# Identity products in TensorE's waits, and 128-column weight loads for 16-column products, in a two-layer hybrid decoder step

### What does this kernel compute?

```python
def even_layer(x, ...):                 # D = 1024
    proj = rmsnorm(x, norm_mix) @ w_in                      # 1024 x 2464
    o_a = attention over 2048 cached and the new tokens     # 8 heads
    # RWKV-7, per token: S = S*w + (S a) b^T + v k^T ; y = S r
    y, S = rwkv7_scan(r, decay, k, v, -kk, kk * a, S0)      # 8 heads, state 64 x 64, S0 per sample
    x = x + concat(o_a, norm(y) * g) @ w_out
    return x + swiglu(rmsnorm(x, norm_ffn), ffn_gu, ffn_down)   # 2816 wide

def odd_layer(x, ...):
    q, k, v, g, xa = split(rmsnorm(x, norm_mix) @ w_in)     # xa: 16 columns, the gate's low rank
    log_a = log_sigmoid(xa @ a2 + ab) / 16
    o, S = gla_chunked(q, k, v, log_a, S0)                  # 4 heads, state 128 x 256
    x = x + (norm(o) * silu(g)) @ w_out
    return x + moe(rmsnorm(x, norm_ffn))                    # 8 experts, 3584 wide, 352 MB of weights
```

### What does the change do?

A helper issues products of the 128x128 identity with itself into a bank that is then free or overwritten; nobody reads the result. It is called at the input transposes (5 and 5), around the key sums that stand beside attention (4 and 2), in the RWKV scan ahead of the first row products and between the samples' state products (3, and 2 ahead of each odd head, eleven in all), ahead of the even output projection (14), at the end of the odd projection (3), and in the GLA output's transposes (4, 8 and 4). In the odd projection the tile of 16 columns loads 128 columns of the piece as weights and writes 128 rows, of which 16 are read.

```diff
+        def keep_busy(t, bank, n):
+            for _ in range(n):
+                t.matmul(ps[bank][:, 0:P], C("ident"), C("ident"), start=True, stop=True)
+
         def projection(name, w_dram, pieces, outs, src, norm=None):
...
                                 mm.then_inc(turned, 1)
+                            keep_busy(t, 6, 5)
                             t.wait_ge(rows_in.sem, 16 * (len(VEC) - 1))
                             t.transpose(ps[5][:, 0:NVEC], vrow[0:NVEC, :], C("ident", NVEC, 0, NVEC)).then_inc(vec_full, 1)
+                            keep_busy(t, 6, 5)
...
                             if b == NB - 1:
                                 for n in range(6):
                                     low_rank(n)
+                                t.wait_ge(lo_act, 1)
+                                keep_busy(t, LOW_BANK[6], 4)
                                 key_sums()
+                                keep_busy(t, LOW_BANK[6], 2)
                                 for n in range(6, 8):
                                     low_rank(n)
...
                             mm.then_inc(n_full, 1)
+                        keep_busy(t, 7, 3)
                         for i in range(2):
                             for h in range(RH):
                                 for c in (2 * i, 2 * i + 1):
...
                             out = ps[h % 2][hs, pr * P:(pr + 1) * P].rearrange("p (a t) -> p a t", a=2)
+                            if h % 2:
+                                keep_busy(t, 7, 2)
                             for b in range(NB):
...
                         mm.then_inc(var_full, 1)
-
+                        t.wait_ge(n_dve, 2)
+                        keep_busy(t, 0, 14)
...
-                                if tile is None:
+                                if width == 16:
+                                    w_hi, w_lo = (x[:, piece % NSP, w * k + at:w * k + at + P] for x in (whi, wlo))
+                                    mm = product(t, bank[:, 0:TOK], w_hi, w_lo, xhi[:, k, :], xlo[:, k, :], k == 0, k == DC - 1)
+                                elif tile is None:
...
                                 mm.then_inc(rc_full, 1)
+                        t.wait_ge(*taken(len(outs) - 4))
+                        keep_busy(t, 4 + len(outs) % 4, 3)
...
                             mm.then_inc(t_full, 1)
+                        keep_busy(t, 2, 4)
                         t.wait_ge(os_act, 6)
                         for q in range(4):
                             mm = t.transpose(ps[1][:, q * P:(q + 1) * P], oS[2][:, q * P:(q + 1) * P], C("ident"))
                         mm.then_inc(t_full, 1)
+                        keep_busy(t, 2, 8)
                         update(0)
-
+                        keep_busy(t, 4, 4)
```

### Where does the old version spend its time?

How to read it: one execution, slowest core, us unless ns; L and a number is a source line. 1 busy time by engine, 2 the same in 40 slices (tenths; PEclk the granted TensorE clock), 3 DMA queues, 4 the chain that set the end, 5 groups by cost and what they waited for, 6 DMA issues and landing times.

```text
span 1725.5 us, 43353 instructions
## 1 busy us (share of the span) xinstructions
PE 1675.4 (97%) x19847; PEld 1123.8 (65%) x19847; DVE 647.5 (38%) x1200; ACT 332.3 (19%) x544; POOL 95.0 (6%) x145
## 2 busy tenths in 40 slices
PE   7999999989999999989999999999999999999997
PEld 6966777979999999968446354363553634536344
DVE  5537658568555348556421110100201002010023
ACT  3222334034333335433200000000000000000001
POOL 0027400000000000000000000000000000000100
PEclk9999999899999999999999999999999999999999
DMA  9243830045444435174999999999999999999995
GB/s 297 69 141 103 247 71 2 3 139 184 147 151 153 143 95 171 49 229 128 400 416 419 417 420 419 416 419 417 419 419 416 420 404 418 419 409 418 404 392 216
DMA packets 173914, 475.36 MB, mean 275 GB/s; under 512 B 31194, under 2 KB 116348, under 8 KB 142836
## 3 DMA queue, kind: packets, MB, share of 16 engines
q1 hardware_dynamic: 169630, 459.49, 69.9%
q0 software_dynamic: 3904, 13.05, 2.2%
q10 hardware_dynamic: 198, 0.05, 0.0%
HBM read 460.25 MB, written 15.44 MB: 276 GB/s over the span
## 4 chain that ended last, share of the span: by engine, by line
PE 51%; DMA 3%; SPq 1%; DVE 1%; ACT 0%; issue 0%; ACTq 0%
PE bank L2731 46%; DMA ring<-in_moe_w_gu 2%; DMA ring<-in_moe_w_down 1%; SPq L2394 1%; PE bank L333 1%; PE bank L334 1%; PE bank L335 1%; PE bank L2583 0%; PE bank L2665 0%; PE bank L2598 0%; PE bank L2658 0%; PE bank L2590 0%; PE bank L2602 0%; PE bank L2617 0%; PE bank L2696 0%
## 5 line engine op out<-in xcount | busy, mean ns | idle before, releaser
L2731 PE MATMUL bank<-ring,x 128*32 128x512 f32 (+1 forms) x6144 | 582.4, 539 | 0.4 <-DMA ring<-in_moe_w_gu 0.4
L2731 PEld LDWEIGHTS bank<-ring,x 128*32 128x32 f32 x6144 | 212.0, 110 | 343.3 <-issue 338.4
L2731 PE MATMUL bank<-ring,hid 128*32 128x256 f32 x5376 | 291.9, 379 | 0.7 <-DMA ring<-in_moe_w_down 0.7
L2731 PEld LDWEIGHTS bank<-ring,hid 128*32 128x32 f32 x5376 | 189.3, 110 | 103.4 <-issue 2.5
L333 PE MATMUL bank<-x_hi,w_hi 128*128 128x320 f32 (+1 forms) x488 | 152.5, 313 | 0.0
L334 PE MATMUL bank<-x_lo,w_hi 128*128 128x320 f32 (+1 forms) x488 | 151.4, 310 | 0.0
L335 PE MATMUL bank<-x_hi,w_lo 128*128 128x320 f32 (+1 forms) x488 | 151.4, 310 | 0.0
L2200 DVE TENSOR_TENSOR w_lo<-ring,w_hi 128x2048 fp32r<-128x2048 f32 (+2 forms) x51 | 112.5, 2208 | 96.9 <-ACT w_hi L2122 96.7
L3105 DVE TENSOR_TENSOR hrow<-sil,bank 128x512 f32<-128x512 f32 (+1 forms) x48 | 26.9, 616 | 296.5 <-PE bank L2731 296.4
L2122 ACT ACTIVATE w_hi<-ring 128x2048 fp32r<-128x2048 f32 (+2 forms) x51 | 94.1, 1848 | 128.2 <-PE bank L335 125.8
L2868 ACT ACTIVATE sil<-bank 128x512 f32<-128x512 f32 (+1 forms) x48 | 22.6, 544 | 442.2 <-PE bank L2731 442.2
(11 more groups left out here) (607 smaller groups left out, 2116.2 us busy)
## 6 DMA issues: line engine op xcount, KB each, us to landing
ring<-in_moe_w_gu SPq DMA_DIRECT2D x128, 1024.0 KB, 24.5
ring<-in_moe_w_down SPq DMA_DIRECT2D x112, 1024.0 KB, 22.1
ring<-in_moe_w_gu SPq DMA_DIRECT2D x128, 768.0 KB, 19.8
ring<-in_ffn_w_gu_even SPq DMA_DIRECT2D x44, 512.0 KB, 4.8
ring<-in_w_in_odd SPq DMA_DIRECT2D x12, 1024.0 KB, 5.4
ring<-in_ffn_w_down_even SPq DMA_DIRECT2D x10, 1024.0 KB, 5.1
proj_ring<-in_w_in_even SPq DMA_DIRECT2D x8, 1024.0 KB, 9.1
pages<-in_cache_mla SPq DMA_DIRECT2D x56, 144.0 KB, 2.7
```

Of the source, the lines that this page charges most:

```text
L2731: mm = t.matmul(ps[banks[g3]][SL * y:SL * y + SL, 0:w], act[:, g3, k, :], m_ring[:, slot, at + y * w:at + (y + 1) * w], start=start, stop= ...
```

### How fast was the old version?

| | |
|---|---|
| median of 3 runs | 1727.37 us (1726.34 to 1728.0) |
| profiled execution, its own time | 1727.27 us |
| its span, first to last instruction | 1725.5 us |
| TensorE busy (PE) | 1675.4 us, 97% |
| VectorE (DVE), ScalarE (ACT) busy | 647.5 us, 332.3 us |
| mean granted TensorE clock | 0.984 of full speed |

### What happened to the run time?

The edit hardly moved the run time (+0.37%).

The changed kernel takes 1735.37 us (median of 19 runs, 1726.18 to 1743.61) against 1726.34 us before (19 runs, 1723.03 to 1736.98): 1.0037 times as long, 95% interval 1.0019 to 1.0055. It is slower by 0.4%, where 1719.7 us had been forecast.

A forecast was written before the change was run, and what follows sets the result against it. TensorE was taken to bound the kernel up to about 830 us, DMA and equally long products after. Half the 17.6 us of clock, 9.0, less 1.3 for the scan's products gave 7.7 us won: 1719.7 us, range 1711.0 to 1726.5.

The forecast's parts named there:

- half of the clock's 17.6 us is won: Half-clock stretches at or behind the changed places would save 17.6 us at full clock; half, 9.0 us, was counted.
- places that had been counted: Half-clock stretches at 14-21 us (2.5), 252-263 (5.2), 331-341 (5.0), 662-666 (1.7), 758-761 (1.5), 778-782 (1.7).
- the strongest way to be wrong: Products hold no clock, cost 2.6 us in the scan, falls move to equally long stretches: about 1730 us; slower given 0.03.
- eleven products on the scan's path cost 1.3 us: In the scan, eleven identity products lie on the path at about 0.12 us each, 1.3 us; most others fill waits free.
- time won ahead of the experts moves the end one for one: Expert weights' queue waits 7.3 us for TensorE's row transposes; the rest is DMA-bound, so earlier gains shift the end equally.
- the prediction's steady 416 to 420: After the row transposes, the expert weights' transfers were read as running at a steady 416 to 420 GB/s.
- the wider weights add no time: In the odd projection, loading wider weights adds no streamed columns and so costs no time.
- priced at 1.7 us: The half-clock stretch at 662 to 666 us would be 1.7 us shorter at full clock.

### Why was the prediction wrong?

**The main cause.** The kernel is slower because TensorE's clock falls to half at about 120 us, in attention over the prompt, where no line of the change stands; by their times it does so in 11 of 19 executions. The stretch lasts 24 us and costs 9.7 us: attention moves from 0.94 us ahead of the kernel before to 8.71 us behind. In the four traces in which the clock falls there, the stage takes 45.0 to 46.4 us, in the four in which it holds 35.3 to 35.4 us. The clock falls behind waits of TensorE of 1.46 and 1.53 us, for VectorE and ScalarE, that the kernel before has too. With identity products in these pauses every one of 12 runs took 1724.0 to 1729.4 us; with the whole change alone 11 of 19 took 1734.9 us or more. The ten products at the input transposes bring it about: alone in the kernel before they put 7 of 12 runs at 1731.0 to 1738.1 us, and without them 11 of the changed kernel's 12 runs stayed at or below 1732.4 us.

**How ten products at 12 us reach a stage at 120 us.** They shift it in time. With the start left alone and six identity products (1.58 us) put ahead of attention, 10 of 12 runs of the kernel before rose to 1734.5 us or more. The moment counted from the first instruction does not decide: the first pause ends at 114.36 us with the whole change, where the clock falls, and at 114.25 us without the start's products, where it holds. An explanation that agrees with the traces, but that none shows outright, is this. The chip raises the clock at the start at a moment of its own, and what counts is how far behind that moment the pauses come. The first scores of attention follow the rise by 99.3 us in the kernel before (119.73 less 20.46) and by 99.5 us in the changed kernel without the start's products, and the clock holds in both traces; with the six products ahead of attention they follow it by 100.7 us, and the clock falls. With the start's ten products the rise comes at another place, among these products or in the first products behind them, and the distance is another one. Where the start's products are in and the pauses are not filled, 27 of 42 runs belong to the longer group: 11 of 19 with the whole change, 7 of 12 with these products alone, 9 of 11 with the scan's eleven left out. The Trainium skill, "TensorE: Matmul & The Clock Gate", section "What's actually happening", says that the chip judges the engine's activity in a window that runs freely and is not reset when a kernel starts, so that the point of transition differs between runs. The two groups of runs of one kernel, 8 and 11 of 19, agree with that.

**The step "half of the clock's 17.6 us is won".** This step failed. The prediction expected stretches at half clock to go and none to come. In the profiled execution 0.94 us were won at the start, 0.69 at the key sums, 1.68 in GLA, 1.00 behind it, and 1.24 in the even output projection, for which nothing had been counted: 5.5 us, and 4.3 of them in places that had been counted, instead of 9.0 (half of 17.6 is 8.8; the prediction's sum goes on with 9.0). But a new stretch came that took 9.7 back. The prediction priced the stretches that the trace showed and treated the rest of the kernel as fixed at full clock, although the pauses of attention stood in that trace as well, with the clock holding. It named a fall in other places as the strongest way to be wrong, at about 1730 us, as stretches of the same length that move. What came was a longer stretch on top of the others, 1735.4 us at the median. The 0.94 us at the start are the difference of one pair of traces: from the first transposes to the first sums of squares the eight traces take 18.1 to 18.5 us without the start's products and 16.4 to 18.6 us with them.

**The step "eleven products on the scan's path cost 1.3 us".** This term was mis-sized: the scan lost 6.1 us with them. The price of 0.12 us was read from transposes against the identity; a plain f32 product of that size stands in the trace as two passes and takes about 0.3 us at full clock (three take 0.83) and 0.57 us at half. The eleven took 4.4 us by themselves. And they did not hold the clock, although 5.0 us for the scan stood in the 17.6 that were halved: the scan's stretch at half clock grew from 10.2 us (331.1 to 341.3) to 13.7 us (342.4 to 356.1). In the three traces with the eleven it lasts 13.7 to 17.1 us, in the five without them 6.8 to 10.2 us. With the pauses of attention filled, leaving the eleven out took the median from 1726.83 to 1719.46 us.

**The step "time won ahead of the experts moves the end one for one".** It held to within 0.9 us: the experts' first product came 11.2 us later, and the span was 12.1 us longer. From that product to the end the eight traces take 890.4 to 891.2 us, and 880 to 1700 us ran at 414 GB/s in both kernels. The page before shows single slices of 404 and 409 GB/s there too, so the prediction's steady 416 to 420 is too smooth a reading; nothing hangs on it.

**The step "the wider weights add no time".** It held for the time: feed-forward and odd projection neither won nor lost. The stretch at half clock, priced at 1.7 us, stayed in the profiled execution (677 to 680 us); the four other traces with the wider weights do not show it, but neither does one of the three without them, so what the weights did to the clock stays open.

**What the change is worth without its two faults.** With the scan's eleven left out and attention's pauses filled, 12 runs took 1718.3 to 1721.3 us, 0.9962 times the kernel before (0.9945 to 0.9979). That this is about the 1719.7 us forecast for the change itself is chance: the kernel before took 1724.05 us beside these runs, so the gain is 4.6 us, where 7.7 us had been forecast, and the forecast had neither of the two faults in it.

Left open: 1.06 us lost in attention over the cached pages, where other traces lose 0.0 to 1.3 us against the kernel before, and the 0.9 us in the expert stage, which is the whole spread of the eight traces.

### What carries over to other kernels?

In this kernel, which TensorE bounds up to the expert stage, an edit of one or two microseconds ahead made a stage fall to half clock that the trace before showed at full clock. Before pricing a gain in clock, list the pauses that pass without a fall in the trace and are as long as those found to bring one about, here 1.5 us. Fill those pauses as well as the ones that are followed by a fall, and fill only waits: products on the path cost their full time and, as in the scan, may hold nothing. Judge such a change by the spread of ten or more runs with the granted clock beside each, not by one profile.

### What did the runs show of the hardware that was not expected?

One pause of 1.46 us was enough for a fall: with the start's ten products alone in the kernel before, the clock fell at 116.4 us, and the wait that ended at 114.70 us is the only one of 0.9 us or more between 96 and 116 us. The same pause passed without a fall in the kernel before. The half clock then lasted 23.9 us in three traces and 30.7 us in this one, although after the whole change TensorE was busy in all 25 us from 120 to 145 at a granted clock of 0.52.

The granted clock of a trace is not to be trusted ahead of its first change. In the kernel before it reads 1.00 from 5 to 10 us, and yet eight transposes take 1.94 us there, 0.24 us each, where sixteen later take 1.97 us, 0.12 each:

```profile
6.16 1.94 PE L528 MATMUL bank<-consts,hT 128*128 128x128 f32 x8 [6.16 <-DMA hT<-in_x_prompt]
```

```profile
5.00:10.00 5.00, 3.58 (x16) 3.14 (x16) 0.69 (x1) 2.31 (x3) 0.00 (x0) 1.00 1.08 252
```

By these durations the engine begins at half clock. With the start's products alone the trace reads 1.00 at 16.9 us too, where a projection product takes 0.47 us, and 0.31 us half a microsecond later. The Trainium skill, "TensorE: Matmul & The Clock Gate", section "Seeing it yourself", warns that the clock's events in a trace have been seen to be unreliable; here the durations decide.
